# The last up projection of an fp32 kernel: a 512-wide and a 256-wide product per k-tile instead of three 256-wide ones

**Trace summary.** One profiled execution on the slowest core, in us unless ns is written; L12 is line 12 of the kernel. 1 busy time (PEld: TensorE's weight loads), 2 busy tenths in 40 slices (PEclk: granted clock), 3 DMA queues, 4 the chain that ended last, 5 costly groups with the idle time before them and its releaser, 6 DMA issues.

```text
span 1133.1 us, 23544 instructions
## 1 busy us (share of the span) xinstructions
PE 1111.0 (98%) x8902; PEld 1069.2 (94%) x8902; DVE 937.4 (83%) x1656; ACT 707.2 (62%) x1034; POOL 182.5 (16%) x233
## 2 busy tenths in 40 slices
PE   7999999999999999999999999999999999999997
PEld 6999999999998999999999988989888999999987
DVE  5899887788888978877888888769997779988784
ACT  6777785566665457875766664555877357766531
POOL 1000241011112200000111122011224100433310
PEclk9999999999999999999999999999999999999999
DMA  7565447655557864334655569575443654655571
GB/s 271 172 227 189 168 162 253 244 191 185 184 176 253 311 231 164 124 117 138 217 184 180 183 223 325 165 267 180 150 150 135 242 186 150 202 195 185 184 272 38
DMA packets 43711, 220.18 MB, mean 194 GB/s; under 512 B 8063, under 2 KB 12656, under 8 KB 22640
## 3 DMA queue, kind: packets, MB, share of 16 engines
q1 hardware_dynamic: 31552, 185.25, 47.5%
q0 software_dynamic: 9264, 30.94, 7.6%
q10 hardware_dynamic: 2816, 2.90, 0.9%
HBM read 217.97 MB, written 1.11 MB: 193 GB/s over the span
## 4 chain that ended last, share of the span: by engine, by line
PE 78%; DVE 12%; ACT 5%; issue 2%; DMA 2%; POOL 0%; DVEq 0%; ACTq 0%
PE ps L884 60%; PE ps L989 7%; DVE wl L570 4%; PE ps L993 4%; ACT wh L556 2%; DMA ada_w<-in_w_ada 1%; PE ps_idle L1170 1%; DVE work L3178 1%; DVE work L2529 1%; DMA work<-running_sums 1%; PE ps_idle L1060 1%; DVE m8s L3176 0%; DVE actr L2371 0%; PE ps L1538 0%; PE ps L1067 0%
## 5 line engine op out<-in xcount | busy, mean ns | idle before, releaser
L570 DVE TENSOR_TENSOR wl<-raw,wh 128x2048 fp32r<-128x2048 f32 x176 | 397.6, 2260 | 56.4 <-ACT wh L556 55.7
L884 PE MATMUL ps<-xh,wl 128*128 128x256 f32 (+1 forms) x1504 | 426.1, 283 | 0.8 <-DVE xl L2371 0.7
L884 PE MATMUL ps<-xh,wh 128*128 128x256 f32 (+1 forms) x1504 | 424.2, 282 | 0.0
L884 PE MATMUL ps<-xl,wh 128*128 128x256 f32 (+1 forms) x1504 | 422.6, 281 | 0.0
L556 ACT ACTIVATE wh<-raw 128x2048 fp32r<-128x2048 f32 (+1 forms) x178 | 333.5, 1876 | 88.6 <-PE ps L884 38.3
L884 PE MATMUL ps<-actr,wh 128*128 128x256 f32 (+1 forms) x1640 | 294.2, 282 | 0.0
L884 PEld LDWEIGHTS ps<-xh,wl 128*128 128x128 f32 x1504 | 283.3, 188 | 3.3 <-issue 1.2
L884 PEld LDWEIGHTS ps<-xl,wh 128*128 128x128 f32 x1504 | 284.2, 189 | 0.5 <-issue 0.5
L884 PEld LDWEIGHTS ps<-xh,wh 128*128 128x128 f32 x1504 | 284.3, 189 | 0.0
L884 PEld LDWEIGHTS ps<-actr,wh 128*128 128x128 f32 x1640 | 251.8, 188 | 0.2
L884 PE MATMUL ps<-actr,wl 128*128 128x256 f32 (+1 forms) x820 | 234.7, 286 | 2.7 <-ACTq L2154 1.4
(11 more groups left out here) (303 smaller groups left out, 1204.4 us busy)
## 6 DMA issues: line engine op xcount, KB each, us to landing
raw<-in_up SPq DMA_DIRECT2D x66, 1024.0 KB, 5.0
ada_w<-in_w_ada POOLq DMA_DIRECT2D x54, 256.0 KB, 5.2
raw<-in_xbc SPq DMA_DIRECT2D x12, 1024.0 KB, 5.2
work<-in_w_ada POOLq DMA_DIRECT2D x42, 256.0 KB, 5.3
raw<-in_z SPq DMA_DIRECT2D x8, 1024.0 KB, 5.1
raw<-in_so SPq DMA_DIRECT2D x8, 1024.0 KB, 5.1
raw<-in_dn0a SPq DMA_DIRECT2D x8, 1024.0 KB, 4.9
raw<-in_dn1a SPq DMA_DIRECT2D x8, 1024.0 KB, 6.1
```

The source lines that it names most:

```text
L570: nc.vector.tensor_tensor(wl[:, b % RING, 0:n], raw[:, b % RING, 0:n], wh[:, b % RING, 0:n].bitcast(F32), ALU.subtract).then_inc(lo_done, 1)
L884: mm = nc.tensor.matmul(o, l, r, start=start and n == 0, stop=stop and n == 2)
```

**Starting point.**

| what | value |
|---|---|
| median of three runs | 1133.69 us (1133.25 to 1135.53) |
| the profiled execution's own time | 1134.87 us |
| its span on the core | 1133.1 us, 23544 instructions |
| TensorE busy | 1111.0 us (98%) |
| VectorE busy | 937.4 us (83%) |
| ScalarE busy | 707.2 us (62%) |
| GpSimd busy | 182.5 us (16%) |
| granted TensorE clock, mean | 0.998 of full speed |

**Reference program.**

```python
xn = rms_norm_2(h, g_ffn[l]) * (1.0 + sc2) + sh2                # 256 tokens x 1024
up = causal_dwconv_2(jnp.dot(xn, w_up[l]), conv_ffn_w[l], conv_ffn_b[l])   # 256 x 5632, 3 taps
val, gte = jnp.split(up, 2, axis=-1)                            # 256 x 2816 each
h = h + ga2 * jnp.dot(jax.nn.silu(gte) * val, w_down[l])
return rms_norm_2(h, g_final)
```

**Patch.** It is made for slabs 2 to 21 of the last up projection.

- TensorE: the normalised input's high and low halves lie in one tensor, `x_halves`, so that one 512-wide product takes the high weights against both; a 256-wide product adds low weights by high input to the first half of the bank. At the last k-tile the narrow product comes first. The order of tiles and k-tiles stays.
- ScalarE: behind the copy of the hidden values and before the first tap it copies the second half of both banks into `scaled` (`low_copied`); the first tap now reads `scaled` and waits for the bank to be given back.
- VectorE: at the head of the stage, before `split_lo`, it adds the first half of both banks to that (two additions), which gives the bank back; the taps read `scaled`.
- Waits: SiLU and the product of gate and value wait for `conv_step`, as in the other two FFNs, where they waited for the bank's return or for `early_conv`.

The order of the stages on ScalarE and VectorE can be seen at the last slab, 21, which is written out behind the loop. First ScalarE before: its rows are the high half of slab 23, SiLU of 20, the hidden copy of 19, the two first taps of 21, then SiLU of 21 and the last two hidden copies.

The diff:

```diff
--- before.py
+++ after.py
@@ -404,8 +404,8 @@
         wh = sb("wh", [P, RING, SLOT], F32R)
         wl = sb("wl", [P, RING, SLOT], F32R)
         x = sb("x", [P, KD, T])
-        xh_wide = sb("xh", [P, KD, T + 2], F32R)
-        xl_wide = sb("xl", [P, KD, T + 2], F32R)
+        x_halves = sb("x_halves", [P, 2, KD, T + 2], F32R)
+        xh_wide, xl_wide = x_halves[:, 0, :, :], x_halves[:, 1, :, :]
         xh, xl = xh_wide[:, :, 0:T], xl_wide[:, :, 0:T]
         actr = sb("actr", [P, 2 * NF * T], F32R)
         FN = 50 * 256
@@ -467,7 +467,7 @@
         c_in, lam_in_sem, wri_in = sem("c_in"), sem("lam_in"), sem("wri_in")
         out_done = sem("out_done")
         gain_done, shift_done, shift_low = sem("gain_done"), sem("shift_done"), sem("shift_low")
-        gain2_done, early_biased, early_conv = sem("gain2_done"), sem("early_biased"), sem("early_conv")
+        gain2_done, early_biased, low_copied = sem("gain2_done"), sem("early_biased"), sem("low_copied")
         (cact_done, ea_done, lam_done, spe_done, pre_done, conv_step, xbc_done, a_done,
          ysq_done, decay_done, xdte_done, low_done, yh_done, yn_done, gated_done, grst_done,
          bt_in, gsil_done, h_done, hh_done, ksq_done, kqn_done, krinv_done, orinv_done, vt_done, min_done,
@@ -1011,6 +1011,24 @@
                             if halved and t == 0 and k == kts // 2:
                                 pe.wait_ge(lo_done, b + RING * i + 1)
                             off = (k - ks[0]) * width + t * P
+                            if first_two:
+                                last = k == ks[-1]
+
+                                def wide():
+                                    return nc.tensor.matmul(bank(g), wh[:, r, off:off + P], x_halves[:, :, k, 0:T],
+                                                            start=k == 0, stop=last)
+
+                                def narrow():
+                                    return nc.tensor.matmul(bank(g)[:, 0:T], wl[:, r, off:off + P], xh[:, k, :],
+                                                            start=False, stop=False)
+
+                                if last:
+                                    narrow()
+                                    mm = wide()
+                                else:
+                                    wide()
+                                    mm = narrow()
+                                continue
                             st, en = begin and k == ks[0], end and k == ks[-1]
                             wp = (wh[:, r, off:off + P], wl[:, r, off:off + P])
                             mm = mm3(bank(g)[:, 0:T], wp, (X[0][:, k, :], X[1][:, k, :]), st, en, False)
@@ -1900,9 +1918,7 @@
                     elif inside(i, j, 0, NF) and not starting:
                         split_hi(act, PL.S[up] + j + LEAD, i)
                     if inside(i, j, 1, NF):
-                        if starting:
-                            act.wait_ge(early_conv, 2 * s - 1)
-                        elif norm_name in DEFERRED:
+                        if norm_name in DEFERRED or first_two:
                             act.wait_ge(conv_step, taps0 + 4 * s - 1)
                         else:
                             given_back(act, tile_group(up, j - 1, 0), i)
@@ -1918,11 +1934,18 @@
                                 given_back(act, tile_group(up, j, t))
                                 A(early_up[:, 2 * j + t, :], early_up[:, 2 * j + t, :], ACT.Identity,
                                   bias=early_up_bias[:, 2 * j + t:2 * j + t + 1]).then_inc(early_biased, 1)
+                        if first_two and not (starting and j < 2):
+                            for t in range(2):
+                                wait_tile(act, up, i, j, t)
+                                if not starting:
+                                    act.wait_ge(conv_step, taps0 + 4 * s + t - 9)
+                                A(scaled[:, 2 * (j % RING) + t, :], bank(tile_group(up, j, t))[:, T:2 * T], ACT.Copy)\
+                                    .then_inc(low_copied, 1)
                         for t in range(2):
                             if starting and j < 2:
                                 act.wait_ge(early_biased, 2 * j + t + 1)
                                 src = early_up[:, 2 * j + t, :]
-                            elif norm_name in DEFERRED:
+                            elif norm_name in DEFERRED or first_two:
                                 given_back(act, tile_group(up, j, t), i)
                                 src = scaled[:, 2 * (j % RING) + t, :]
                             else:
@@ -2801,6 +2824,13 @@
                         first_scaled(1)
                     if starting and j == 1:
                         split_lo(dve, PL.S[up] + 4)
+                    if first_two and inside(i, j, 0, NF) and not (starting and j < 2):
+                        for t in range(2):
+                            g = tile_group(up, j, t)
+                            wait_tile(dve, up, i, j, t)
+                            dve.wait_ge(low_copied, 2 * s + t - 3)
+                            give_back(V.tensor_tensor(scaled[:, 2 * (j % RING) + t, :], bank(g)[:, 0:T],
+                                                      scaled[:, 2 * (j % RING) + t, :], ALU.add), g)
                     if deferred and inside(i, j, 0, NF):
                         for t in range(2):
                             wait_tile(dve, up, i, j, t)
@@ -2811,9 +2841,7 @@
                         split_lo(dve, PL.S[up] + j + LEAD, i)
                     if inside(i, j, 1, NF):
                         dve.wait_ge(gsil_done, NF * f + s)
-                        if starting:
-                            dve.wait_ge(early_conv, 2 * s)
-                        elif deferred:
+                        if deferred or first_two:
                             dve.wait_ge(conv_step, cs0 + 4 * s)
                         else:
                             given_back(dve, tile_group(up, j - 1, 1), i)
@@ -2827,19 +2855,14 @@
                                 if d == 1:
                                     dve.wait_ge(pre_done, pre0 + 2 * s + t + 1)
                                 else:
-                                    dve.wait_ge(conv_step, cs0 + (4 if deferred else 2) * s + t + 1)
+                                    dve.wait_ge(conv_step, cs0 + 4 * s + t + 1)
                                 if starting and j < 2:
                                     src = early_up[:, 2 * j + t, :]
                                 else:
-                                    src = scaled[:, 2 * (j % RING) + t, :] if deferred else bank(tile_group(up, j, t))
+                                    src = scaled[:, 2 * (j % RING) + t, :]
                                 ins = tap(pre[:, 2 * (j % RING) + t, :], src,
                                           vdyn(f"up_w{f}", 44 * (2 - d) + 2 * s + t), d)
-                                if d == 2 and starting and j < 2:
-                                    ins.then_inc(early_conv, 1)
-                                elif d == 2 and not deferred:
-                                    give_back(ins, tile_group(up, j, t))
-                                else:
-                                    ins.then_inc(conv_step, 1)
+                                ins.then_inc(conv_step, 1)
 
                 repeat(dve, NF, stage, 1)
                 residual3(dn, r + 1, scale, to, f == 1, between, scaled_by)
```

**After the run.** Run time stayed within half a per cent, up by 0.15%.

The changed kernel took 1136.08 us in the median of 18 runs (1134.42 to 1138.55); the kernel before, in 18 runs beside it, 1134.11 us (1133.15 to 1136.99). The ratio is 1.0015, 95% interval 1.0008 to 1.0021. That is 1.97 us more, where 2.5 more was forecast, and less than the 2.3 us (0.2%) that the prediction took as the line between slower and the same; the interval leaves 1 out, so a small loss is there.

A forecast was written before the change was run, and what follows sets the result against it. TensorE, busy for 98% of the span, was taken as the bound. A late slab 5, 18 turns of 5.60 and 7.57 at the end put slab 24 2.5 us later; on 1133.69 that gave 1136.2 us, range 1134.0 to 1141.5.

The forecast's parts named there:

- What a pair is worth: TensorE, 20 slabs: 16 pairs of products each instead of triples, 1.8 us less if nothing makes it wait.
- The start of slab 5: TensorE begins slab 5 2.5 us later, as its split now stands behind ScalarE's copies and VectorE's additions.
- The turn: One round of VectorE and ScalarE per slab, third tap to third tap: 5.57 us summed, 5.60 taken, against TensorE's 5.62.
- the ring: Per slab: SiLU, hidden copy, bank copy, two additions, split, gate product, three taps, then SiLU again; 5.57 us in sum.
- near miss of GpSimd and the split: GpSimd's hidden subtraction ends at 1.71 us after the third tap, VectorE's split starts at 1.77; 0.03 us charged per turn.
- a sign against its chain: In the profile after: copies waiting for TensorE would prove wrong the chain where additions wait for copies and copies for SiLU.
- The end: Slab 24, third of the down projection, is split 7.57 us after slab 23 and begins 2.5 us later than before.
- The ports: Rival, 12%: GpSimd's subtraction falls inside VectorE's split every turn; gate product 0.96, turn 6.14, slab 24 12.2 us later, 1145.9.
- a wait of 1 to 2 us before slab 24: Sign in the profile after: TensorE waits a second time, 1 to 2 us, ahead of the down projection's third slab.
- slabs of 5.62 from slab 5 on: TensorE alone, after its late start at 967.96, takes 5.62 us a slab and would reach slab 24 at 1074.74.

The follow-up runs named there:

- split_first: Changed kernel with VectorE's split put ahead of the two additions in each turn; 5.5 us over the kernel before, ratio 1.0050.
- copies_mid: Changed kernel with ScalarE's bank copies ahead of the SiLU of the slab before; 0.4 us over the kernel before, ratio 1.0002.
- lead_three_copies: Changed kernel with splits three slabs ahead and bank copies ahead of the SiLU; 1.8 and 2.3 us under the kernel before, ratios 0.9983 and 0.9978.
- busy_wait: Changed kernel with five unused fp32 products on TensorE ahead of its wait for slab 5; 1.6 us over the kernel before, ratio 1.0012.
- lead_three: Changed kernel with this stage's splits three slabs ahead instead of two; 0.9 us under the kernel before, ratio 0.9991.
- before_lead_three: Kernel before (triples, no copies or additions) with this stage's splits three slabs ahead; 0.8 us under the kernel before, ratio 0.9993.

**Why the prediction was right.**

The time was 0.1 us from the forecast. That it is so near is luck: the kernel before measured 0.42 higher beside the changed one (1134.11) than in the three runs from which the forecast started (1133.69). The difference between the two kernels is the fair test: 2.5 us forecast, 1.97 measured, 2.41 in the two traces. By its own line of 2.3 us the prediction gave "slower" 56% and "same" 41%; 1.97 lies on the side of "same". Step by step:

- **What a pair is worth** (1.8 us): 1.94, once nothing waits.
- **The start of slab 5** (2.5 us late): 2.56. The re-ordering of ScalarE's stage of slab 2 came out as worked out, every row within 0.08 us once the earlier start of slab 2 is taken off.
- **The turn** (5.57 by the sum, 5.60 taken): 5.54 where the ring alone sets it. The 0.03 for a near miss of GpSimd and the split was not needed; GpSimd ended at 969.68, the split began at 969.85. In the second half of the stage it is 5.61, because copies wait for TensorE. The prediction had named such copies as a sign against its chain, and there the chain no longer holds. The mean of 5.57 meets the sum by chance.
- **The end** (slab 24's split 7.57 behind slab 23's): 1074.49 - 1066.92 = 7.57.
- **The ports**: 0.42 and 0.73, as in the other up stage. That rival was wrong for this order. In `split_first`, `copies_mid` and `lead_three_copies` the subtraction does fall into the split (1.91, 2.25 and 2.42 us in the mean), and in none of them is what it costs on the ring that TensorE waits for.
- **What was missed**: a wait of 1 to 2 us before slab 24 was foretold, and there is none. The step that let TensorE do slabs of 5.62 from slab 5 on was wrong: the clock added 1.41 us to them. TensorE then reaches slab 24 behind its split, and on the way it also holds up the copies and so the splits.

Two errors of about the same size met here. The turn was taken 0.06 too long, which makes 1.1 to 1.2 us over 18 turns; the clock was taken at nothing. `busy_wait` shows the sum with the clock kept: slab 24 starts 127.50 us behind slab 2, 1.47 more than in the kernel before (126.03), with a wait of 0.42. So 0.94 of the 2.41 us in the trace come from the clock. That the forecast of the difference came so near the trace is in that part luck; the late start, the order of the chain and the end were worked out rightly.

Small slips in its working changed nothing: by its own sum a turn of 5.5 gives plus 0.7, not 0.8, and one of 5.89 plus 7.7, not 7.8; and its numbers give a wait of 3.0 us at slab 5, where its list of signs says some 2 (measured: 2.82).

My first theory on how to mend it was wrong three times. I took the lateness of one split for the fault, and put that split first; but each turn is a ring through both engines, and what is put first brings its own waits along. What helped was taking out the link that needed no waiting (the copies behind the SiLU), and giving every split a slab's time in hand. Neither alone was clearly under the kernel before (`copies_mid` 0.4 over, `lead_three` 0.9 under with an interval that reaches 0); both together were, twice.

Left open: where the 0.8 us of `before_lead_three` come from, if they are real; the trace shows 0.25 of them in this stage. The spread of slab 2's start (945.70 to 948.55) was not followed up. And why the clock fell behind one wait and not behind another is not known.

**What to carry to other kernels.**

A product that is cheaper for the bound engine (the one that sets the pace) moves work to the others, and that work can land on the ring that feeds the bound engine. So go round the ring from one operation to its next turn, add up the starts, and compare the sum with the bound engine's step before anything else. Where the ring is nearly as long as the step (here 5.54 against 5.62), a late start is made up only slowly. In this kernel a better place for the late operation alone made the ring longer; one more stage of lead for the splits, together with copies that no longer stand behind a wait they do not need, gave the gain. And when the bound engine begins to stand still, look at its granted clock behind the wait as well, and add what that costs. When a sum comes out, ask each of its terms for its own measurement: here two of them were wrong and made up for one another.

**What the runs showed of the hardware.**

TensorE's granted clock behind a wait for a split, as a share of its upper level of 2.4 GHz, in the rows of this study: 1.00 after waits of 1.00, 1.27, 1.39 and 2.53 us (twice); 0.56 to 0.58 for about 4 us after one of 2.82, near the lower level of 1.2 GHz; below 1.00 after 3.00 (0.80 and 0.86 in the two windows of 10 us from 966 on) and after 4.61 (0.90 and 0.76 there). With products into an unused bank in place of most of the 2.82 it stayed at 1.00. Each of these is one wait in one profile, and no rule is worked out from them.
